# A two-layer inference step on one core: the samples' state step moved inside the chunk stage, and the attention's input stages made one

### What does this kernel compute?

```
def step(S, inp):
    r_t, d_t, k_t, v_t, kk_t, a_t = inp
    sa = einsum('bhij,bhj->bhi', S, -kk_t)
    S = S * d_t[:, :, None, :] + sa[..., None] * (kk_t * a_t)[:, :, None, :] + v_t[..., None] * k_t[:, :, None, :]
    return S, einsum('bhij,bhj->bhi', S, r_t)
```

```
kv = rmsnorm(h, ln_kv) @ w_kv              # 1536 columns: six streams of 4 heads
k_sel, k_win = rope(kv[2]), rope(kv[4])    # rotary on two streams
new_rows = [kv[0], kv[1], k_sel, kv[3]]    # outputs, token by token
kc, vc = compress(kv[0]), compress(kv[1])  # gelu(pairs of sub-blocks @ w1 + bias) @ w2
qg = rmsnorm(h, ln_mix[1]) @ w_qg          # 1024 query and 48 gate columns
q_rot, gates = rope(q), sigmoid(g)
```

### Which lines change?

The samples' state step loses its three stages. In the chunk stage ACT gathers the samples' columns of the six vectors, PE turns them (6 transposes, before the first product), ACT moves them out, and SP sends them through DRAM into `vec`; S lies in slot 0, so `low_rank` first stores the residual to DRAM, and `rwkv_finish` loads it again. DVE works on S in four quarters of 16 rows, 8 pieces each, 32 pieces: three after each take of TT of chunk 1 in pairs 1 and 2, two in pair 3 until they run out. POOL has no part in it. `rwkv_finish` takes over the turning and storing of Z and, before its eighth centring product, the samples' output.

The attention's inputs become one norm with two outputs (its SP stream loads the first two weight tiles and the rotary tables) and one stage, `nsa_inputs`: 20 tiles through a ring of two buffers; between them on PE the rotary partner products, the row transposes, bias and compression; then the gates as 16 products of 260 columns and five transposes back. The stores and the key copies go from SP's queue to POOL's. The compression weights are loaded once, here, where the sample attention keeps them; the prompt attention stage does not load them any more.

```diff
 def rwkv_chunks(c):
+    S = c.flat(0)[:, 0:HD * HD].rearrange("p (i j) -> p i j", j=HD)
+    QUARTER = HD // 4
...
         @block.sync
         def _(sp):
             sp.dma_start(table, io["consts"][:, lo:hi]).then_inc(table_in, 16)
+            sp.dma_start(S, io["state_wkv"][0].rearrange("b h i j -> (b h) i j")).then_inc(state_in, 16)
+            sp.wait_ge(vectors_moved, 2)
+            sp.dma_start(c.state_vectors.rearrange("n b (k e) -> (b k) n e", k=KT), vector_rows).then_inc(vectors_out, 16)
+            sp.wait_ge(vectors_out, 16)
+            sp.dma_start(vec, c.state_vectors.rearrange("n b (h d) -> (b h) n d", d=HD)).then_inc(vectors_in, 16)
...
+            def sample_step(piece):
+                q, step = piece // 8, piece % 8
+                rows = slice(QUARTER * q, QUARTER * q + QUARTER)
+                part = S[:, rows]
...
+                if piece:
+                    dve.drain()
+                if step == 0:
+                    tt(inner_1, part, key(4), ALU.mult)
+                if step == 1:
+                    nc.vector.tensor_reduce(sa[:, rows], inner_1, AX.X, ALU.add)
+                    tt(part, part, key(3), ALU.mult)
+                if step == 2:
+                    tt(inner_1, key(5), val(sa[:, rows]), ALU.mult)
...
+                if stem == "TT" and u == 1 and i >= 1:
+                    for piece in islice(pieces, 3 if i < 3 else 2):
+                        sample_step(piece)
...
 def rwkv_finish(c):
...
+            sp.dma_start(sample_rows, c.state_outputs.rearrange("b (k e) -> (b k) e", k=KT)).then_inc(sample_in, 16)
+            sp.dma_start(c.slot(0), c.residual).then_inc(residual_in, 16)
...
+            for k in range(KT):
+                last = nc.tensor.transpose(c.bank[6 + k // 4][0:HD, P * (k % 4):P * (k % 4) + P], Z[:, k, :], c.ident)
+            last.then_inc(state_turned, 1)
...
+def nsa_inputs(c):
+    tiles = [(wide_kv, x_kv, kv, m) for m in (4, 5, 8, 9, 0, 1, 2, 3, 6, 7, 10, 11)]
+    tiles += [(wide_q, x_mix, q_plain, m) for m in range(KT)]
...
+    rms_norm(c, c.slot(0), [("kv", x_kv), ("mix1", x_mix)], c.slot(4), ahead)
...
+            for t in range(2, len(tiles)):
+                sp.wait_ge(done, t - 1)
+                load_tile(sp, t)
...
+            def turn_rows(x):
...
+                if x >= 2:
+                    pe.wait_ge(rows_moved, x - 1)
...
+            for t in range(len(tiles)):
+                tile(t)
+                if 1 <= t <= 4:
+                    partner(t - 1)
+                if NKV + 1 <= t:
+                    partner(4 + t - NKV - 1)
+                if NKV <= t < NKV + TT + 1:
+                    for x in range(3):
+                        turn_rows(3 * (t - NKV) + x)
+                if t == NKV + 5:
+                    turn_encoding()
+                if t == NKV + 6:
+                    bias()
+                if t == NKV + 7:
+                    compress(0)
+                    compress(1)
+            partner(4 + KT - 1)
...
+            for n in range(TT + 1):
+                if n >= 1:
+                    turn(3 + n)
+                for a in range(3):
+                    take_rows(3 * n + a)
```

More of the change, by code:

```diff
@@ L1 @@
 from contextlib import ExitStack
+from itertools import islice
 import numpy as np
@@ L1968, in _ @@
-        @block.scalar
-        def _(act):
-            act.wait_ge(hid_in, 1)
-            act.wait_ge(bias_out, 1)
-            for v in range(2):
-                nc.scalar.activation(G[v], c.bank[6 + v][:, 0:KVH * NCMP_P].rearrange("p (g n) -> p g n", g=KVH),
-                                     ACT.Gelu_apprx_tanh, bias=c.cmp_bias[:, v:v + 1]).then_inc(hid_out, 1)
-def gates(c):
-    nc, io = c.nc, c.io
-    x, NGATE = c.slot(1), 3 * NH
-    w = c.work[:, 0:KT * NGATE].rearrange("p (k n) -> p k n", n=NGATE)
-    with c.stage("gates") as st:
-        loaded, full, ready, stored = (st.sem(n) for n in ("weight_loaded", "gates_in_psum", "gates_ready", "stored"))
-        cleared = st.sem("rows_cleared")
-        block = st.block()
+                sp.dma_start(w2[:, v, :], io["cmp_w2"][v]).then_inc(small_in, 16)
@@ new lines, in _ @@
+        @block.scalar
+        def _(act):
+            for t in range(len(tiles)):
+                _, _, dst, m = tiles[t]
+                act.wait_ge(done, t + 1)
+                nc.scalar.activation(halves(dst[:, m, :]), c.pair[t % 2], ACT.Copy).then_inc(moved, 1)
+            for v in range(2):
+                act.wait_ge(hidden_in, v + 1)
+                nc.scalar.activation(G[v], c.bank[6 + v][:, 0:KVH * NCMP_P].rearrange("p (g n) -> p g n", g=KVH),
+                                     ACT.Gelu_apprx_tanh, bias=c.cmp_bias[:, v:v + 1]).then_inc(hidden, 1)
+            act.wait_ge(gates_in, 1)
+            nc.scalar.activation(halves(gates_t), c.pair[0][0:NGATE], ACT.Sigmoid).then_inc(gates_out, 1)
@@ L1993, in _, with turn @@
         @block.vector
         def _(dve):
+            tt, copy = nc.vector.tensor_tensor, nc.vector.tensor_copy
+            def turn(x):
+                src, dst, m = turns[x]
+                part = parts[x % 2]
+                dve.wait_ge(swapped, x + 1)
+                tt(halves(part), c.pair[2], halves(sin), ALU.mult).then_inc(swap_taken, 1)
+                tt(dst[:, m, :], src[:, m, :], cos, ALU.mult)
+                dve.drain()
+                tt(dst[:, m, :], dst[:, m, :], part, ALU.add).then_inc(rotated, 1)
@@ L1999, in _ @@
+            turn(9)
+            dve.wait_ge(bias_in, 1)
+            tt(c.cmp_bias, c.bank[7][:, 0:2], b1, ALU.add).then_inc(bias_out, 1)
+            turn(10)
+            turn(11)
+            dve.drain()
+            for a, src in enumerate((q_plain, q_rot)):
                 for q in range(2):
```

590 lines of the change are left out of this document (275 added, 315 removed).

### What did one profiled run look like?

One profiled execution on the slowest core, in us unless ns is written; L12 is line 12 of the kernel. 1 busy time (PEld: TensorE's weight loads), 2 busy tenths in 40 slices (PEclk: granted clock), 3 DMA queues, 4 the chain that ended last, 5 costly groups with the idle time before them and its releaser, 6 DMA issues. The chain is left out here.

```text
span 2631.3 us, 44731 instructions
## 1 busy us (share of the span) xinstructions
PE 2152.0 (82%) x17491; PEld 1407.7 (53%) x17491; DVE 903.4 (34%) x1751; ACT 488.9 (19%) x1119; POOL 459.1 (17%) x530
## 2 busy tenths in 40 slices
PE   3899728997964999958858688889999996499994
PEld 2678628996653333326747455545555575233333
DVE  4654374442322122121221466534345213112123
ACT  1321001222001111100000155533334201011110
POOL 0143022220002233320000233300000000333321
PEclk7999969999785999978868699999999996699996
DMA  2398221000234799912132210065555726399952
GB/s 68 112 294 272 72 117 53 4 4 7 56 69 177 308 384 388 373 76 72 48 99 64 58 38 1 1 205 166 181 174 170 226 64 212 104 397 373 377 235 102
DMA packets 240414, 408.16 MB, mean 155 GB/s; under 512 B 56762, under 2 KB 194267, under 8 KB 214212
## 3 DMA queue, kind: packets, MB, share of 16 engines
q1 hardware_dynamic: 194292, 350.21, 37.4%
q0 software_dynamic: 38656, 50.83, 6.3%
q10 hardware_dynamic: 7264, 4.36, 0.6%
HBM read 499.60 MB, written 79.44 MB: 220 GB/s over the span
## 5 line engine op out<-in xcount | busy, mean ns | idle before, releaser
L1633 PE MATMUL banks<-slots,work 128*64 128x512 f32 x1536 | 343.3, 600 | 0.1
L402 PE MATMUL banks<-slots,work 128*128 128x260 f32 x1152 | 260.1, 390 | 5.0 <-DMA work<-in_w_kv 2.1
L2572 PE MATMUL banks<-slots 128*128 128x508 f32 x512 | 249.0, 601 | 8.7 <-ACT work L2672 7.4
L402 PEld LDWEIGHTS banks<-slots,work 128*128 128x128 f32 x1152 | 223.2, 194 | 41.5 <-issue 6.1
L1633 PEld LDWEIGHTS banks<-slots,work 128*64 128x64 f32 x1536 | 106.5, 138 | 203.1 <-issue 201.8
L979 PE MATMUL banks<-slots 64*64 64x64 f32 x5632 | 189.3, 223 | 21.9 <-POOL slots L1039 7.0
L979 PEld LDWEIGHTS banks<-slots 64*64 64x64 f32 x5632 | 185.6, 140 | 23.7 <-POOL slots L1039 11.0
L660 PE MATMUL banks<-slots,work 128*128 128x260 f32 x768 | 175.4, 387 | 4.9 <-DMA z_state<-in_consts 4.5
L1659 PE MATMUL banks<-slots,work 128*64 128x512 f32 x768 | 175.3, 598 | 3.6 <-DVE work L1711 3.6
L2643 DVE COPY slots<-banks 64x256 f32<-64x256 f32 x256 | 109.3, 427 | 168.3 <-PE banks L2477 164.0
L660 PEld LDWEIGHTS banks<-slots,work 128*128 128x128 f32 x768 | 145.6, 191 | 33.5 <-issue 5.7
(11 more groups left out here) (404 smaller groups left out, 2986.6 us busy)
## 6 DMA issues: line engine op xcount, KB each, us to landing
slots<-in_moe_wgate SPq DMA_DIRECT2D x64, 1024.0 KB, 14.4
slots<-in_moe_wup SPq DMA_DIRECT2D x64, 1024.0 KB, 16.5
slots<-in_moe_wdown SPq DMA_DIRECT2D x64, 1024.0 KB, 12.9
sample_cache_rows<-in_cache_kv POOLq DMA_DIRECT2D x128, 256.0 KB
slots<-in_cache_kv SPq DMA_DIRECT2D x256, 128.0 KB, 2.2
slots<-sample_cache_rows SPq DMA_DIRECT2D x32, 512.0 KB, 5.8
slots<-sample_cache_rows SPq DMA_DIRECT2D x64, 256.0 KB, 5.9
slots<-expert_result_rows SPq DMA_DIRECT2D x8, 1024.0 KB, 6.9
```

The costliest lines, as they stand in the source:

```text
L402: last = nc.tensor.matmul(c.pair[u][0:out_rows, s, :], ring[u][:, k, :], x[:, k, HALF * s:HALF * s + HALF], start=(k == 0), stop=(k == kt ...
L1633: last = mm(c.bank[v][SEAT * j:SEAT * j + SEAT, :], xt[v][:, k, SEAT * j:SEAT * j + SEAT], weights.gate_up_of[2 * s + j][:, k], start=(k = ...
L2572: last = mm(HIDDEN[:, 0:KVH * NCMP_S], s.w1[:, u // NB, j, :], s.xt[u % 2][:, :, j % 8, first:first + NCMP_S], start=(j == 0), stop=(j == 15))
```

### How fast was the old version?

| | us |
|---|---|
| median of 3 runs (2628.91 to 2630.66) | 2630.5 |
| the profiled execution | 2632.92 |
| its span, first to last instruction | 2631.3 |
| sample stages (first DMA at 309.02, next stage's first at 368.71) | 59.7 |
| chunk stage (368.71 to the last L1071, 631.89 plus 0.69) | 263.9 |
| state-out stage until the finish's products run on (632.90 to 641.77) | 8.9 |
| end of the first attention norm (1194.10 plus 5.45) to the prompt attention (1498.85) | 299.3 |

### What was expected?

PE bounds the chunk stage; sample stages have engines waiting for each other, and PE idles or runs half clock around the inputs' tiles. -64.6 and -86.8 give -151.4: 2632.9 to 2481.5, 2479 on the median's scale; range 2463 to 2502.

### What happened to the run time?

Change in run time: -5.3%.

The changed kernel takes 2490.94 us (median of four runs, 2487.45 to 2494.69) against 2630.58 for the kernel before, measured beside it: a ratio of 0.9466, 95% interval 0.9444 to 0.9487, or 139.6 us less. A second set of five runs gave 2491.63 (2489.45 to 2497.02). The forecast was 2479, range 2463 to 2502. The profiled execution took 2487.45 us with a span of 2485.8; that of before took 2632.92, so between the two profiles lie 145.5 us where 151.4 were forecast.

A forecast was written before the change was run, and what follows sets the result against it.

The forecast's parts named there:

- Samples' stages: The three sample stages before the chunk stage go: 59.7 us less.
- (a): Head of the chunk stage: six ACT copies and six transposes hide beside the wait for masks: 0, bounds 0 and +3.1.
- (b): Chunk stage: DVE's pieces ahead of Z's update make PE wait in pairs 1 and 2: +4 us, bounds 0 and 40.
- (c): Residual's store in `low_rank` and load in `rwkv_finish`, about 20 us each, stay hidden: 0; +8 kept for the range.
- (d): Start of `rwkv_finish`: with Z's transposes there, products run on earlier, -6.4 us; copies, samples' output and a new wait, +1.
- (e): Clock after shorter PE pauses: -1.5 us opening the chunk stage, -2 at the start of `rwkv_finish`; bounds 0 to -10.
- Attention inputs: Norm done to prompt attention: 212.5 us in the joined stage instead of 299.3, so -86.8 us.
- Tiles late: Attention inputs: with two buffers, weight tiles come late, 1 us on 16 tiles: 2495 us; chance 0.14.
- Pieces at each group: Chunk stage: eleven groups cost PE 1.5 us each instead of two at 2: about +13, 2492 us; chance 0.12.
- The clock gives more: Bias stays at full clock (-7) and `rwkv_finish` speeds up by up to 10: 2462 to 2470 us; chance 0.13.
- Load pace: Joined inputs stage runs at its loads' pace, slower; at 15 us per tile 160 are added, 2639 us; chance 0.02.
- a stage's end that waits: A stage's end still waits for the residual or POOL's stores: +20, 2499 us; chance 0.03.

The follow-up runs named there:

- masks_quarter: The changed kernel with GpSimd's masks cut to a quarter of their columns from the second pair on, sample pieces in their places: 2482.25 us in one run.
- finish_filled: The changed kernel with ten extra matmuls (results not used) in `rwkv_finish`, where PE stands 2.3 us for the first reciprocal: 2476.70 us in one run.
- combined: The changed kernel with pieces in pairs 0 to 2, none before Z, finish pause filled, two row copies before rotation, bias spread, warm norm matmuls: 2474.59 us.

### Why was the prediction right, and where it was off?

The sign, the size and the mechanism held; the median lies 12 us above the forecast. In the two profiles the miss is 5.9 us: 7.6 too little in chunk and finish stage, 0.8 in the inputs and 0.2 behind them, less the 2.7 us ahead of them, which are chance and hide as much of the miss. The other 6 us are between profile and median: the first profile of after was the fastest of its four runs, 3.5 below their median, while that of before was 2.4 above its own, which is how the forecast had come from 2481.5 to 2479. Over the six profiles of this code the two stages take 317.9 to 322.6 us, mean 321.1, against 319.4 and 319.3 before: +1.7 where -4.9 was forecast. One sign of the forecast failed in the first profile and held in the second: `rwkv_finish` within 50 us (51.6, then 49.2). The pairs grew by 3.6 and 4.0 us where some 2 were forecast. Tying a forecast to one profiled execution cost as much here as all its terms did.

- **Samples' stages, -59.7.** Gone, as the change makes it; what took their place is in the next terms.
- **(a) The head, 0.** 312.05 - 306.32 = 5.7 us to the first copy of the pairs against 5.2 before: +0.5, inside its bounds.
- **(b) The pieces, +4.** 4.5 us of waits, at the place and with the cause named (two waits, Z's update behind the first group, DVE and POOL in turns), and 1.9 of them without POOL, where the prediction had said some 2. The instruction was 1.22 us and not 1.11: four of 1024 elements take 4.88 us together, one of 4096 takes 4.43. The Trainium skill, GPSIMD Engine Reference, "Key points", says that GpSimd contends with instructions of VectorE that have two SBUF inputs. `masks_quarter` agrees: the two instructions of that kind took 2.16 and 2.13 us beside POOL's masks, and 1.35 and 1.32 with a quarter of them.
- **(c) The residual, 0.** Held: neither stage's end waits for it, and the store landed after 12.6 us, not 20.
- **(d) The finish start, -6.4 and +1.** The products that ran on at 641.77, 8.87 us after the old stage's start at 632.90, run on at 579.37, 2.47 after 576.90: 6.4. The +1 cannot be told from what the clock does there.
- **(e) The clock, -3.5. This step failed.** I took the shorter pause ahead of the chunk stage, and the work ahead of the gates, for a gain. Neither came: pair 0 takes 56.4 to 58.7 us in the seven profiles of this code, 56.7 before. Instead the clock was lower in most of them in pair 1 (0.97 in five of seven, 1.00 before) and in pair 2 (0.95 in six of seven, 0.97 before), which are 1.5 and 3.1 us longer so than in `finish_filled`, where both kept 1.00. With (a) and (b) 0.5 us off each, the clock is some 6.6 of the 7.6 us. And the finish stage kept its half clock in the second half, because the pause in the middle of it was the cause, and I had only looked at the one ahead of it. `finish_filled` showed that 9.4 us lay there, near the 10 of the bound, and that the change as made could not get them.
- **Attention inputs, 212.5.** 213.3. Cold start 2.8 for 3.5, partners 10.5, row transposes 15.5 for 16.6 (four waits of 1.9 us), bias and the tile behind it 12.2 for 14.0, compression 7.1, gates 7.1, tail 7.7 for 7.5; one late tile, 1.8, and one slow one, 1.7, had not been foreseen.
- **Rivals.** Tiles late: one in twenty. Pieces at each group: out, since PE waits for DVE behind no other group by more than 0.3 us. The clock gives more: no. Load pace, and a stage's end that waits: no.

### What carries over to other kernels?

Before work is put on an idle engine, look at who stands behind it in that engine's queue: the pieces made TensorE wait in two of their eleven places, 2.6 and 1.9 us, where the next instruction was the one that it needed and four instructions stood ahead of it. In a third such place two instructions cost nothing. When an engine at half clock sets the pace, look for the pause ahead of the fall, also a short one inside the stage; ten matmuls there, their results not used, gave more here (9.4 us of the stage) than any other of the edits that went into `combined`. Count the records that such matmuls make, not the calls, and compare one profile's stage with a second profile's before calling 2 us an effect.

### What did the runs show of the hardware?

- A pause of 2.3 us of TensorE (waiting for a reciprocal) was followed by the 1.2 GHz level for the rest of the stage (granted 0.50 over the next 16.7 us, PE busy 16.65 of them); with the pause filled it stayed at 2.4 GHz (1.00 over 12 us).
- One kernel's `low_rank` came out at 46.9 us in one profile and 48.7 in another, with 1.00 and 0.81 granted over the same 18 us, and the same finish stage at 47.6 to 51.6 us in six profiles. The runs of one kernel spread over 7 to 10 us (0.3 to 0.4%); how much of that is the clock, no profile shows.
- One-column products, 64 records in a row, took 9.2 us, and the tile behind them 10.1 instead of 7.0; four records between wide products added 0.36 us at a granted clock of 1.00, and no tile was slow.
- DVE's instructions of 1024 elements took 1.22 us alone and 2.13 to 2.16 beside GpSimd's masks, and those 1.7 us each instead of 1.4.
- TensorE stood for 3.1 us with no releaser in the profile in two kernels whose 2 MB store of S fell into pair 2 (370 GB/s moved from 475 to 478.5 us in one of them); the cause is open.
